# A projection stage whose latent statistics and products move ahead of its query products

### Which function is being tuned?

```python
h = rms_norm(x, norm1_gain)
proj = h @ w_in                                   # latent q 256, latent kv 128, rotary key 32, GLA values, ...
mq = (rms_norm(m_q_a, mla_q_gain) @ mla_w_qb).reshape(B, S, 8, 96)
mkv = (rms_norm(m_kv_a, mla_kv_gain) @ mla_w_kvb).reshape(B, S, 8, 64 + 64)
mk_nope, mv = mkv[..., :64], mkv[..., 64:]
mk = jnp.concatenate([mk_nope, broadcast(m_k_rope)], axis=-1)
mq = rms_norm(mq, q_norm_gain)
mk = rms_norm(mk, k_norm_gain)
# rotary embedding of the last 32 of each head, then attention, GLA, output projection, mixture of experts
```

### What was edited?

On ScalarE the squares of the latents of tile i+2 come ahead of the logarithm and exponential that give the head norms of tile i. On VectorE the products that norm the latents of tile i+2 come ahead of the four products that norm the queries of tile i, and the normed input tile is made at the end of a pass, for tile i+5, where it was made in the middle of it, for tile i+4; the one of tile 1 is made ahead of the loop.

```diff
--- before.py
+++ after.py
@@ -470,9 +470,6 @@
                         e.wait_ge(s("g_set"), 1)
                     e.activation(out=vo[:, t, :, 0:64],
                                  in_=P[6][:, :].rearrange("p (h d) -> p h d", h=8), func=AF.Copy)._wait_ge(s("p_up"), 4 * t + 4).then_inc(s("a_v"), 1)
-                    q_ = stq[t % 4]
-                    e.activation(out=q_[:, 8:24], in_=q_[:, 8:24], func=AF.Ln, scale=1.0 / 96, bias=EPS)._wait_ge(s("v_ssum"), 3 * (t + 1)).then_inc(s("a_rqk"), 1)
-                    e.activation(out=q_[:, 8:24], in_=q_[:, 8:24], func=AF.Exp, scale=-0.5)._wait_ge(s("a_rqk"), 2 * t + 1).then_inc(s("a_rqk"), 1)
                 t = i + 2
                 if 0 <= t < NT:
                     q_ = stq[t % 4]
@@ -484,6 +481,14 @@
                     e.activation(out=sqj[:, 0:128], in_=P[1][:, 256:384], func=AF.Square, accum_out=q_[:, 1:2],
                                  scale=SQ2)._wait_ge(s("a_stat"), 5 * t + 1).then_inc(s("a_stat"), 1)
                     e.activation(out=sqj[:, 0:32], in_=P[1][:, 384:416], func=AF.Square, accum_out=q_[:, 4:5])._wait_ge(s("a_stat"), 5 * t + 2).then_inc(s("a_stat"), 1)
+                t = i
+                if 0 <= t < NT:
+                    q_ = stq[t % 4]
+                    e.activation(out=q_[:, 8:24], in_=q_[:, 8:24], func=AF.Ln, scale=1.0 / 96, bias=EPS)._wait_ge(s("v_ssum"), 3 * (t + 1)).then_inc(s("a_rqk"), 1)
+                    e.activation(out=q_[:, 8:24], in_=q_[:, 8:24], func=AF.Exp, scale=-0.5)._wait_ge(s("a_rqk"), 2 * t + 1).then_inc(s("a_rqk"), 1)
+                t = i + 2
+                if 0 <= t < NT:
+                    q_ = stq[t % 4]
                     e.activation(out=q_[:, 2:4], in_=q_[:, 0:2], func=AF.Ln, scale=1.0 / 256, bias=EPS).then_inc(s("a_stat"), 1)
                     e.activation(out=q_[:, 2:4], in_=q_[:, 2:4], func=AF.Exp, scale=-0.5)._wait_ge(s("a_stat"), 5 * t + 4).then_inc(s("a_stat"), 1)
                 t = i + 1
@@ -543,6 +548,7 @@
             e.wait_ge(s("v_yy"), 1)
             fold(rr[:, :, :], PI / 2)
             scale_x(0)
+            scale_x(1)
             e.wait_ge(s("d_gm"), 32)
             for i in range(-3, NT + 1):
                 if i == 8:
@@ -562,9 +568,6 @@
                     e.tensor_scalar(out=q_[:, 16:24], in0=q_[:, 16:24], scalar1=q_[:, 4:5], scalar2=None, op0=ALU.add)._wait_ge(s("v_ssum"), 3 * t + 1).then_inc(s("v_ssum"), 1)
                     e.tensor_reduce(out=q_[:, 8:16], in_=sqn[:, 0:768].rearrange("p (h d) -> p h d", h=8), axis=AX.X,
                                     op=ALU.add)._wait_ge(s("a_sqn"), 3 * (t + 1)).then_inc(s("v_ssum"), 1)
-                t = i + 4
-                if t < NT:
-                    scale_x(t)
                 t = i
                 if 0 <= t < NT:
                     u = t % 2
@@ -573,13 +576,6 @@
                         e.wait_ge(s("g_rope"), 2 * (t - 1))
                     e.tensor_tensor(out=qkf[u][:, 8:16, 0:64], in0=P[5][:, :].rearrange("p (h d) -> p h d", h=8),
                                     in1=bcast_ap(q_[:, 16:17], [[1, 8], [0, 64]]), op=ALU.mult)._wait_ge(s("a_rqk"), 2 * t + 2).then_inc(s("v_qk"), 1)
-                    for nb in range(2):
-                        pv = P[3 + nb][:, 0:384].rearrange("p (h d) -> p h d", h=4)
-                        rq = q_[:, 8 + nb * 4:9 + nb * 4]
-                        e.tensor_tensor(out=rg[u][:, nb * 4:nb * 4 + 4, :], in0=pv[:, :, 64:96], in1=bcast_ap(rq, [[1, 4], [0, 32]]),
-                                        op=ALU.mult).then_inc(s("v_qk"), 1)
-                        e.tensor_tensor(out=qkf[u][:, nb * 4:nb * 4 + 4, 0:64], in0=pv[:, :, 0:64], in1=bcast_ap(rq, [[1, 4], [0, 64]]),
-                                        op=ALU.mult).then_inc(s("v_qk"), 1)
                 t = i + 2
                 if 0 <= t < NT:
                     q_ = stq[t % 4]
@@ -593,10 +589,24 @@
                     if t >= 4:
                         e.wait_ge(s("g_rope"), 2 * (t - 3))
                     e.tensor_copy(out=kg[t % 4][:, :], in_=P[1][:, 384:416]).then_inc(s("v_ab"), 1)
+                t = i
+                if 0 <= t < NT:
+                    q_ = stq[t % 4]
+                    u = t % 2
+                    for nb in range(2):
+                        pv = P[3 + nb][:, 0:384].rearrange("p (h d) -> p h d", h=4)
+                        rq = q_[:, 8 + nb * 4:9 + nb * 4]
+                        e.tensor_tensor(out=rg[u][:, nb * 4:nb * 4 + 4, :], in0=pv[:, :, 64:96], in1=bcast_ap(rq, [[1, 4], [0, 32]]),
+                                        op=ALU.mult).then_inc(s("v_qk"), 1)
+                        e.tensor_tensor(out=qkf[u][:, nb * 4:nb * 4 + 4, 0:64], in0=pv[:, :, 0:64], in1=bcast_ap(rq, [[1, 4], [0, 64]]),
+                                        op=ALU.mult).then_inc(s("v_qk"), 1)
                 t = i - 1
                 if 0 <= t < NT:
                     e.tensor_scalar(out=qhT[0:96, :, t * 128:(t + 1) * 128], in0=Pb[0][:, :].rearrange("p (h n) -> p h n", h=8)[0:96, :, :],
                                     scalar1=gcol[0:96, 0:1], scalar2=None, op0=ALU.mult)._wait_ge(s("p_qtr"), t + 1).then_inc(s("v_qhT"), 1)
+                t = i + 5
+                if t < NT:
+                    scale_x(t)
 
         def pool_proj(e):
             e.dma_start(out=wm[:, :, :], in_=wm_d[:, :, :]).then_inc(s("d_wm"), 16)
```

### What did one profiled run look like?

One profiled execution on the slowest core, in us unless ns is written; L12 is line 12 of the kernel. 1 busy time (PEld: TensorE's weight loads), 2 busy tenths in 40 slices (PEclk: granted clock), 3 DMA queues, 4 the chain that ended last, 5 costly groups with the idle time before them and its releaser, 6 DMA issues.

```text
span 997.4 us, 19899 instructions; the slowest of 8 cores (953.0 to 997.4 us)
## 1 busy us (share of the span) xinstructions
PE 739.8 (74%) x6942; PEld 454.4 (46%) x6942; DVE 457.8 (46%) x996; ACT 539.4 (54%) x910; POOL 400.6 (40%) x580
## 2 busy tenths in 40 slices
PE   0677875766999999999969876766776677676571
PEld 0344543322455666656535533334554455454341
DVE  5477776797035555544534343686252122122111
ACT  3578775675489999988857733341331222222120
POOL 4176667366045433432423100056444434342621
PEclk9999898898979999998977997885797988789776
DMA  8699999899989766899974399896399999999963
GB/s 182 145 146 152 150 116 109 105 119 113 110 123 111 104 98 98 136 134 111 147 89 67 80 334 242 247 244 205 89 256 257 265 264 256 256 274 259 287 120 57
DMA packets 59031, 166.02 MB, mean 166 GB/s; under 512 B 14381, under 2 KB 14861, under 8 KB 58405
## 3 DMA queue, kind: packets, MB, share of 16 engines
q0 software_dynamic: 30640, 86.66, 60.3%
q1 hardware_dynamic: 27145, 74.94, 24.7%
q10 hardware_dynamic: 1152, 3.15, 0.9%
HBM read 198.15 MB, written 80.87 MB: 280 GB/s over the span
## 4 chain that ended last, share of the span: by engine, by line
PE 37%; DMA 25%; issue 13%; POOL 11%; DVE 9%; ACT 3%; SPq 0%; POOLq 0%; DVEq 0%; ACTq 0%
PE pb L1006 12%; DMA hs<-h_rows,LL 9%; PE pb L1022 6%; DMA out<-yq,LL 5%; DMA X<-x 4%; PE pb L707 2%; PE pb L1617 2%; POOL qkf L612 2%; DMA wkvb<-mla_w_kvb 2%; POOL w_bf L337 2%; DMA hq<-h_rows,LL 2%; PE pb L856 2%; PE pb L902 1%; DMA out<-X 1%; POOL rgB L612 1%
## 5 line engine op out<-in xcount | busy, mean ns | idle before, releaser
L1046 ACT ACTIVATE pbuf<-pb 128x1024 bf16<-128x1024 f32 x256 | 253.3, 1023 | 35.5 <-PE pb L1006 32.0
L1006 PE MATMUL pb<-qhT,khT 96*128 96x512 bf16 x512 | 164.4, 404 | 2.8 <-ACT pbuf L1046 2.0
L337 POOL DMA_DIRECT2D w_bf<-w_exp x174 | 90.8, 522 | 168.5 <-PE pb L1006 145.8
L1022 PEld LDWEIGHTS pb<-vo,pbuf 128*128 128x128 bf16 x2048 | 102.9, 101 | 75.8 <-issue 21.1
L1671 ACT ACTIVATE xT<-pb 128x1024 bf16<-128x1024 bf16 x32 | 32.8, 1025 | 175.4 <-PE pb L1591 149.6
L1022 PE MATMUL pb<-vo,pbuf 128*128 128x65 bf16 x2048 | 110.6, 198 | 7.4 <-issue 6.8
L1519 POOL DMA_INDIRECT out<-yb,LL x32 | 51.1, 1596 | 138.8 <-DMA out<-yq,LL 65.9
L1617 PE MATMUL pb<-xT,wsl 128*128 128x160 bf16 x1024 | 95.0, 253 | 1.1 <-issue 0.8
L1617 PEld LDWEIGHTS pb<-xT,wsl 128*128 128x128 bf16 x1024 | 85.5, 108 | 11.4 <-issue 5.4
L1704 DVE TENSOR_SCALAR yb<-pb,LL 128x512 f32<-128x512 f32 x32 | 24.0, 751 | 142.2 <-PE pb L1628 122.0
L1265 PE MATMUL pb<-wo,hT 128*128 128x512 bf16 x256 | 65.5, 416 | 0.8 <-DVEq L134 0.8
(11 more groups left out here) (292 smaller groups left out, 1456.1 us busy)
## 6 DMA issues: line engine op xcount, KB each, us to landing
w_bf<-w_exp POOLq DMA_DIRECT2D x174, 256.0 KB, 11.4
wsl<-w_bf SPq DMA_DIRECT2D x108, 384.0 KB
xt<-x SPq DMA_DIRECT2D x16, 512.0 KB, 12.4
X<-x SPq DMA_DIRECT2D x16, 512.0 KB, 8.5
out<-X SPq DMA_DIRECT2D x16, 512.0 KB, 9.8
wsl<-w_exp POOLq DMA_DIRECT2D x12, 384.0 KB, 12.6
h_rows<-hb SPq DMA_DIRECT2D x16, 256.0 KB, 8.6
wsl<-w_bf ACTq DMA_DIRECT2D x8, 384.0 KB
```

The costliest lines, as they stand in the source:

```text
L337: e.dma_start(out=wbf[r0:r0 + 64, c * 2048:(c + 1) * 2048], in_=bass.AP(wexp_d, r0 * 6144 + c * 2048, [[6144, 64], [1, 2048]])).then_inc(s ...
L1006: ins = e.matmul(PA[n % 2][:, kt * 512:(kt + 1) * 512], lhsT=khT[0:96, h, k * 128:(k + 1) * 128], rhs=qhT[0:96, h, qb * 512:(qb + 1) * 512 ...
L1022: ins = e.matmul(P[4 + par][:, q * 66:q * 66 + 65], lhsT=pbuf[m % 4][:, kt * 512 + q * 128:kt * 512 + (q + 1) * 128], rhs=vo[:, k, h, 0:65 ...
L1046: e.activation(out=pbuf[n % 4][:, :], in_=PA[n % 2][:, :], func=AF.Exp, scale=scale)._wait_ge(s("p_s"), n + 1).then_inc(s("a_p"), 1)
```

### How fast was the old version?

| | before |
|---|---|
| median of 3 runs | 996.95 us (990.28 to 1005.09) |
| profiled execution | 999.07 us |
| span of its slowest core | 997.4 us |
| spans of the eight cores | 953.0 to 997.4 us |
| TensorE busy | 739.8 us (74%) |
| ScalarE busy | 539.4 us (54%) |
| VectorE busy | 457.8 us (46%) |
| GpSimd busy | 400.6 us (40%) |

### What happened to the run time?

Change in run time: -1.0%.

| | before | after |
|---|---|---|
| median of 21 runs each | 996.12 us | 991.97 us |
| mean of the same runs | 997.3 us | 989.3 us |
| ratio to before | | 0.9897, 95% interval 0.9849 to 0.9946 |
| a round of the projection stage at full granted clock, reduction to reduction, core 2 | 8.38 to 8.40 us | 7.29 us |
| first to last keys written (16 tiles), mean of 8 cores | 118.2 us | 105.2 us |

What follows compares the result with a forecast made beforehand. It took a ring between engines, with ScalarE and VectorE waiting on each other, to bound a projection round: 0.45 us over 16 rounds, 7 us, less 1 us for the clock, gives 6 us and 991 us, between 981 and 1001.

Steps and rivals of the forecast that it cites:

- ScalarE's wait of 1.18 us a round would be filled: Projection stage: latent squares fill ScalarE's wait for VectorE's reduction; by ScalarE alone a round falls about 1.1 us, to 7.3.
- a ring through TensorE would hold the round at 7.9 us: Projection stage: VectorE's products, then TensorE's transposes and down product, with statistics and up products, limit the gain to 0.45 us a round.
- 16 rounds gain alike: Projection stage, one round a tile of 128 tokens: 0.45 us saved in each of about 16 rounds, 7 us.
- the normed tile moves into VectorE's wait: VectorE, projection stage: the normed tile (1.27 us) leaves the way between the reduction and the query products.
- a lower clock would take back 1 us: Projection stage: rounds in which the clock falls below full take 1 us off the 7 us gain, leaving 6 us.
- the way to the slower side would be a ring of 8.9 us closed by the normed tile's wait for the root: Projection stage: normed tile waits for the root, holds the next reduction; 16 rounds cost 8 us, kernel takes 1005 us.
- the stages behind keep their length and start earlier: Stages after the projection stage: they start earlier by its 6 us gain, with their length unchanged.

### Why was the prediction right, and which step was not?

The time predicted, 991 us, and the range, 981 to 1001 us, held the measured 991.97 us. That the two are within 1 us is luck in part: the forecast took 6 us off, while the stage gave 13.0 us and the whole 4 us by the medians of all runs and 10 us by the ratio above.

**The main cause.** The kernel is faster because a round of the projection stage takes 7.29 us where it took 8.40, and it takes that only because ScalarE's and VectorE's orders changed together. From first to last keys the stage took 118.2 us before and 105.2 us with all changes. With ScalarE's old order put back it took 120.9 us and the kernel 1002.3 us (ratio 1.0055, interval 0.9997 to 1.0113); with ScalarE's new order alone it took 123.7 us and the kernel 1005.0 us (ratio 1.0095, interval 1.0048 to 1.0143). Before, a round was held by ScalarE's wait for the reduction of the squared heads. Filling that wait with the latent squares brings the round down to 7.81 us at full granted clock, and there two things hold it. The first is a ring through TensorE: the down product shares its PSUM bank with the transposed keys, and the bank is free only after VectorE's last read, which stood behind its key and query products. Taking the query products and the normed tile off this way, both together, brings the round to 7.29 us. The second is the clock: on that ring a round in which TensorE's granted clock fell to 0.82 or 0.83 took 9.48 to 10.0 us, and with the new order alone six of ten rounds were of that kind, which turns its gain into a loss. With all changes the clock was 0.98 to 1.00 from 60 to 145 us on every core of the profiled execution. That it stays up because of the new order is not shown.

**That ScalarE's wait of 1.18 us a round would be filled: right.** It fell from 14.2 to 4.4 us in 12 rounds. By ScalarE alone the prediction put a round at 7.3 us, and 7.29 us were measured, but that agreement is luck: the round of after is not held by ScalarE. VectorE is busy for 6.76 us of it and waits 0.53 us for the logarithm and exponential, and the chain of waits runs through it.

**That a ring through TensorE would hold the round at 7.9 us: wrong, and this is the step that failed.** The prediction forecast 0.45 us a round and 6 us in all; the stage gave 1.1 us a round and 13.0 us, with 11.4 us left at the start of the attention. The ring that it summed goes from the down product over ScalarE's statistics and VectorE's products to the query eviction, behind which TensorE may transpose the input and start the next down product. In the kernel after this way closes in 7.30 us and even has a little slack, the 0.19 us that ScalarE still waits inside it. In one round of the kernel after, taken from start to start, it is 1.42 us from the end of the down product to the head logarithm, 0.50 to the key product, 0.60 to the latent products, 0.75 to the query products, 1.06 to the query eviction, 0.88 to the transposes of the input, 0.52 to the down product and 1.57 for that. The prediction's terms were larger in three places, and as it lists them they come to 8.45 us, more than the 7.9 us that it estimated. The up products (0.8 us) were put in series with VectorE's products though they run beside them: the query eviction ends at 105.42, the last up product starts at 105.23, and the transposes follow at 105.56. The query products were put down with their listed durations, 1.4 us, where they follow each other in 1.06 us, since each is listed as starting before the one ahead has ended (0.28 us long, the next one 0.20 us later). The latent products and the copy behind them, put down at about 1.0 us, took 0.75 us. A ring of about the predicted length exists, by another way: where VectorE's query products stand ahead of its latent products, the way through the bank of the down product and the transposed keys holds the round at 7.81 us at full granted clock.

**That 16 rounds gain alike: wrong.** On core 2 the ten rounds behind the first keys took 85.8 us before and 73.3 us after; the last five took 31.8 and 31.4 us, since the pipeline empties there and its rounds are of another kind. So the gain was larger in a round than forecast, and in fewer rounds.

**That the normed tile moves into VectorE's wait: right, but given no price of its own.** With it back in the middle the stage took 109.0 us, 3.8 us more than with it at the end, and a round 7.71 us instead of 7.29.

**That a lower clock would take back 1 us: wrong.** The granted clock from 60 to 145 us rose from 0.92 to 1.00 on core 2, and was 0.98 to 1.00 on all cores against 0.90 to 0.92 before. So the clock gave something back. TensorE's wait before the transposed keys fell from 21.1 to 12.2 us in 12 rounds. In the kernel before, ScalarE waited for TensorE's transposed latents (from 60 to 160 us: us in total, times, longest):

```profile
ACT abT L493 <- PE pb L423: 1.5, 4, 0.4
```

No such wait is on the list of after. Two stretches of before (stretch, length; TensorE, its weight loads, VectorE, ScalarE, GpSimd; granted clock, DMA share, GB/s):

```profile
69.60:78.00 8.40, 5.91 (x51) 3.71 (x49) 6.62 (x16) 6.91 (x21) 5.21 (x14) 1.00 0.98 146
78.00:86.40 8.40, 5.91 (x45) 3.75 (x43) 6.62 (x16) 6.91 (x21) 5.22 (x14) 0.86 0.99 154
```

The rounds that end at 77.97 and 86.36 us took 8.38 and 8.39 us from reduction to reduction; the next, behind the fall of the clock, took 8.78 us, and so did the one from 103.54 to 112.32. Over the nine rounds from 61.20 to 138.06 us of core 2 that is 1.4 us more than nine rounds at 8.39 us, an estimate. It is a small part of the 13.0 us; the larger part is the round at full clock, 7.29 instead of 8.39 us.

**That the way to the slower side would be a ring of 8.9 us closed by the normed tile's wait for the root: not what happened.** VectorE's list of waits after the change has no wait for the root, and a kernel with VectorE's two moves alone has rounds of 8.95 us for another reason, a later reduction that ScalarE waits for.

**That the stages behind keep their length and start earlier: held as far as it can be seen.** The first attention product comes 11.4 us earlier on the mean of the cores. Whether a part of the stage's 13.0 us is lost behind it, as the smaller gains of the total (4, 8 or 10 us, by how the runs are taken) would have it, stays open, since the interval of 5 to 15 us holds both.

### What carries over to other kernels?

In a software pipeline over several engines no part of a reordering has a price of its own: list the rings that an instruction stands in (who frees its PSUM bank, who reads it last) and move what is on the ring together with what fills the wait. Here the half that fills the longest wait cost 0.9% when made alone and the halves together gave 1.0%. When a ring is summed from a timeline, take the distance from start to start of what stands in series and leave out what runs beside it; the prediction put this ring at 7.9 us where it was 7.30 us at most. Look at the granted clock round by round before a longer stage is put down to an order: here a round of 7.81 us at full clock became one of 9.5 to 10 us at the lower one, because TensorE lay on the ring. A stage whose time agrees within 2% on all eight cores shows a gain that the total, with a scatter of 2.7% over the 21 runs of the changed kernel, only just does.

### What did the runs show of the hardware?

GpSimd and VectorE held each other up when the change brought their instructions together. GpSimd's half-width rotary product (rgB), 128x128 f32 from two SBUF tiles, in the kernel before and in the kernel after (duration in ns, least, median and most):

```profile
L612 POOL TENSOR_TENSOR rgB<-rg,cs x16: 450/452/567, 65.4 to 125.4; 128x128 f32<-128x128 f32 x16
```

```profile
L622 POOL TENSOR_TENSOR rgB<-rg,cs x20: 447/1012/1730, 61.7 to 129.0; 128x128 f32<-128x128 f32 x20
```

After, this product runs beside the normed tile, VectorE's only long instruction with two SBUF inputs. In the other direction VectorE's addition over eight columns took a median of 0.24 us before, 0.45 us after and 0.92 us with ScalarE's order put back, and one of 0.84 us in that kernel ended 0.03 us after the GpSimd instruction beside it. GpSimd was busy for 74.40 us of 85 after and 52.33 before, with the same work in a tile, though more tiles pass in that time. From 60 to 130 us TensorE waits for GpSimd only once, 0.4 us, so the stretched products cost next to nothing there, while VectorE's addition lies on the chain with 0.45 us a round. From 130 to 160 us TensorE waits for GpSimd twice, 4.4 us in all.

The first of the two rgB products takes 1.73 us, which is its 0.45 us and the whole 1.27 us of the normed tile beside it. The Trainium skill, in "SBUF — State Buffer", section "SBUF: two separate sides", has a VectorE instruction with two SBUF inputs and a GpSimd instruction that reads SBUF arbitrate for one pair of ports, which the first to start holds for its whole instruction while the other fully blocks. The trace agrees as to the full block, by the sum just given. Which of the two came first it does not show, since the product that was held up is listed as starting at 83.33, ahead of the normed tile at 83.47.
